# A 31-tap depthwise convolution on TensorE by 64x64 tiles in four positions

**Trace summary.** One profiled execution on the slowest core, in us unless ns is written; L12 is line 12 of the kernel. 1 busy time (PEld: TensorE's weight loads), 2 busy tenths in 40 slices (PEclk: granted clock), 3 DMA queues, 4 the chain that ended last, 5 costly groups with the idle time before them and its releaser, 6 DMA issues.

```text
span 1628.5 us, 25118 instructions
## 1 busy us (share of the span) xinstructions
PE 1595.0 (98%) x9804; PEld 1371.8 (84%) x9804; DVE 1209.4 (74%) x1174; ACT 982.1 (60%) x1053; POOL 105.3 (6%) x106
## 2 busy tenths in 40 slices
PE   8999999999999999999999999999999999999998
PEld 6868999998878888888888888888887998889997
DVE  5986554465558988888989889898897857765554
ACT  4245434464547787877778787877876554445443
POOL 1012000000017000000000000000211000000000
PEclk9999999999989999999999999999999999999999
DMA  9405545542229899898989989898997540145450
GB/s 339 158 1 220 188 175 207 182 156 105 104 107 387 337 387 424 334 417 334 420 359 392 407 347 419 335 418 347 400 377 294 179 145 3 45 165 207 177 186 26
DMA packets 53498, 415.59 MB, mean 255 GB/s; under 512 B 6456, under 2 KB 6928, under 8 KB 12208
## 3 DMA queue, kind: packets, MB, share of 16 engines
q1 hardware_dynamic: 49872, 403.45, 63.2%
q0 software_dynamic: 3552, 11.09, 2.2%
HBM read 406.08 MB, written 8.44 MB: 255 GB/s over the span
## 4 chain that ended last, share of the span: by engine, by line
PE 88%; DVE 9%; issue 1%; ACT 1%; DMA 0%; DVEq 0%; SPq 0%; ACTq 0%
PE ps L2019 26%; PE ps L2021 26%; PE ps L2020 26%; DVE big L1798 2%; DVE f L1798 2%; PE ps L2515 2%; PE ps L2371 1%; PE ps L2093 1%; PE ps L2004 1%; PE ps L2077 0%; PE ps L2362 0%; PE ps L2310 0%; PE ps L866 0%; ACT h_t L756 0%; DMA x_t<-in_x 0%
## 5 line engine op out<-in xcount | busy, mean ns | idle before, releaser
L1059 DVE TENSOR_TENSOR wl<-raw,wh 128x2048 fp32r<-128x2048 f32 x194 | 444.1, 2292 | 61.0 <-ACT wh L1054 58.4
L2019 PE MATMUL ps<-wh,f_r 128*128 128x512 f32 x1152 | 455.4, 395 | 0.0
L2020 PE MATMUL ps<-wl,f_r 128*128 128x512 f32 x1152 | 449.3, 390 | 0.0
L1054 ACT ACTIVATE wh<-raw 128x2048 fp32r<-128x2048 f32 x192 | 368.3, 1918 | 98.7 <-PE ps L2021 55.3
L2021 PE MATMUL ps<-wh,f_r 128*128 128x512 f32 x1088 | 424.6, 390 | 0.0
L2019 PEld LDWEIGHTS ps<-wh,f_r 128*128 128x128 f32 x1152 | 217.1, 188 | 44.5 <-issue 0.5
L2020 PEld LDWEIGHTS ps<-wl,f_r 128*128 128x128 f32 x1152 | 217.1, 188 | 43.4
L2021 PEld LDWEIGHTS ps<-wh,f_r 128*128 128x128 f32 x1088 | 204.3, 188 | 43.5
L2019 PE MATMUL ps<-ht_t_r,wh 128*128 128x256 f32 x832 | 236.7, 284 | 1.2 <-DVE h_t_r L814 1.0
L2020 PE MATMUL ps<-h_t_r,wh 128*128 128x256 f32 x832 | 235.5, 283 | 0.0
L2021 PE MATMUL ps<-ht_t_r,wl 128*128 128x256 f32 x832 | 235.5, 283 | 0.0
(11 more groups left out here) (420 smaller groups left out, 1996.3 us busy)
## 6 DMA issues: line engine op xcount, KB each, us to landing
raw<-in_ws SPq DMA_DIRECT2D x195, 1024.0 KB, 10.9
raw<-in_ws SPq DMA_DIRECT2D x49, 2048.0 KB, 7.7
big<-in_ws SPq DMA_DIRECT2D x48, 1024.0 KB, 10.9
f<-in_ws SPq DMA_DIRECT2D x24, 1024.0 KB, 10.5
ring<-in_ws SPq DMA_DIRECT2D x4, 2048.0 KB, 17.3
items<-big SPq DMA_DIRECT2D x8, 512.0 KB, 13.6
gb<-in_gains SPq DMA_DIRECT2D x5, 512.0 KB, 14.2
ring<-in_ws SPq DMA_DIRECT2D x2, 1024.0 KB, 13.3
```

What stands on the lines that cost most here:

```text
L1054: nc.scalar.activation(half_of(wh, h % SPLIT), ring_half(h % HALVES), ACT.Copy).then_inc(S("high"), 1)
L1059: nc.vector.tensor_tensor(half_of(wl, h % SPLIT), ring_half(h % HALVES), half_of(wh, h % SPLIT).bitcast(F32), ALU.subtract).then_inc(S("sp ...
L2019: first = nc.tensor.matmul(bank, xh, h, start=start, stop=False)
L2020: nc.tensor.matmul(bank, xh, l, start=False, stop=False)
```

**Timings so far.**

| | us |
|---|---|
| median of 3 runs | 1629.04 |
| lowest and highest | 1628.84, 1630.88 |
| the profiled execution, its own time | 1630.31 |
| its span, first to last instruction | 1628.5 |
| PE busy | 1595.0 |
| DVE busy | 1209.4 |
| ACT busy | 982.1 |

**Task.**

```python
def conformer_conv(h, w_in, b_in, w_dw, b_dw, ln_g, ln_b, w_out, b_out):
    u = h @ w_in + b_in
    a, gate = jnp.split(u, 2, axis=-1)
    u = a * jax.nn.sigmoid(gate)
    u = lax.conv_general_dilated(
        u, w_dw[:, None, :].astype(u.dtype),
        window_strides=(1,), padding=[(CONV_WIDTH - 1, 0)],
        dimension_numbers=("NWC", "WIO", "NWC"),
        feature_group_count=D_MODEL) + b_dw
    u = layer_norm(u, ln_g, ln_b)
    u = jax.nn.silu(u)
    return u @ w_out + b_out
```

**Change tried.** PE now takes each tap by 64x64 tiles. A diagonal matrix of 128 weights is kept as 64 columns: rows 0 to 63 hold one diagonal block, rows 64 to 127 the other. A tap is two products of 64x64 with 256 columns. For the even ones of a group's list (k even) the upper half of the channels goes to the upper half of the bank `("cv", i)`, and the lower half to the lower. For the odd ones the halves are crossed, and go to a second bank, `("cw", i)`. So the four positions of the array are used in turn. At the end ACT copies the second bank to SBUF (`crossed`), and PE multiplies it with `SWAP`, a 128x128 matrix that exchanges the halves, onto the first bank (`uncross`), one group behind the tap products. ACT's order becomes: copy of cw 4, copy of cw 5, result of group 4, copy of cw 7, result of group 5.

ACT makes 86 diagonals of 128x64 and not 64 of 128x128; four more small instructions make `UNIT2` and `SWAP`. `SHARED` goes from 2 to 24, so DVE does 7 taps of group 7, and PE 24. Three names are added to the plan of the banks, which moves every later name of `pre` by three banks: `("T", 1, 0)` to `("T", 1, 3)` come to lie in banks 1 to 4, and `("ff", 0)` in bank 1. The plan of `post` starts anew and stays as it was.

```diff
-SHARED = 2
+SHARED = 24
...
         for i in CONV_PE + (DC - 1,):
             pre.add(("cv", i))
+            pre.add(("cw", i))
...
-        DIAG = ([f1[:, t * P:(t + 1) * P] for t in range(16)] + [h_t[:, t * P:(t + 1) * P] for t in range(16)]
-                + [big[:, 8192 - (t + 1) * P:8192 - t * P] for t in range(30)]
-                + [ring[:, 3 * UNIT + t * P:3 * UNIT + (t + 1) * P] for t in range(SHARED)])
+        DIAG = [t[:, k * CHUNK:(k + 1) * CHUNK] for t in (f1, h_t) for k in range(32)]
+        DIAG += [big[:, 8192 - (k + 1) * CHUNK:8192 - k * CHUNK] for k in range(2 * TAPS + SHARED - len(DIAG))]
+        CW = {i: big[:, 5120 + k * SEQ:5120 + (k + 1) * SEQ] for k, i in enumerate(CONV_PE + (DC - 1,))}
+        SWAP = big[:, 5888:5888 + P]
+        UNIT2 = big[:, 6016:6016 + CHUNK]
...
+                    for k in range(2):
+                        part, cut = slice(k * CHUNK, (k + 1) * CHUNK), slice((1 - k) * CHUNK, (2 - k) * CHUNK)
+                        ch(nc.scalar.activation(UNIT2[part], C("ident")[part, part], ACT.Copy))
+                        ch(nc.scalar.activation(SWAP[:, part], C("ident")[:, cut], ACT.Copy))
                 for n in range(i * per, min((i + 1) * per, len(DIAG))):
                     w = VEC["w_dw"] + TAP_OF[n][1] * DC + TAP_OF[n][0]
-                    nc.scalar.activation(DIAG[n], C("ident"), ACT.Copy, scale=vec[:, w:w + 1]).then_inc(S("diag"), 1)
-            for i in CONV_PE:
+                    nc.scalar.activation(DIAG[n], UNIT2, ACT.Copy, scale=vec[:, w:w + 1]).then_inc(S("diag"), 1)
+            def crossed(i):
+                bank = filled(act, pre, ("cw", i))
+                let_go(pre, ("cw", i), nc.scalar.activation(CW[i], bank[:, 0:SEQ], ACT.Copy))
+
+            crossed(CONV_PE[0])
+            for i, after in zip(CONV_PE, CONV_PE[1:] + (DC - 1,)):
+                crossed(after)
                 bank = filled(act, pre, ("cv", i))
...
+            def uncross(i):
+                b, k = pre.at[("cw", i)]
+                pe.wait_ge(pre.free[b], k + 1)
+                ins = nc.tensor.matmul(ps[pre.at[("cv", i)][0]][:, 0:SEQ], SWAP, CW[i], start=False, stop=True)
+                closed(pre, ("cv", i), ins)
+
+            last = None
             for i in CONV_PE + (DC - 1,):
                 bank = opened(pe, pre, ("cv", i))
+                other = opened(pe, pre, ("cw", i))
                 mine = [n for n in range(len(TAP_OF)) if TAP_OF[n][0] == i]
                 pe.wait_ge(S("glu"), i + 1)
                 pe.wait_ge(S("diag"), mine[-1] + 1)
-                for n in mine:
+                for k, n in enumerate(mine):
                     t = TAP_OF[n][1]
-                    ins = nc.tensor.matmul(bank[:, 0:SEQ], DIAG[n], U[:, i, t:t + SEQ], start=(n == mine[0]), stop=(n == mine[-1]))
-                    if n == mine[0]:
-                        pay(ins)
-                closed(pre, ("cv", i), ins)
+                    for r in range(2):
+                        src = slice(r * CHUNK, (r + 1) * CHUNK)
+                        dst = src if k % 2 == 0 else slice((1 - r) * CHUNK, (2 - r) * CHUNK)
+                        ins = nc.tensor.matmul((bank, other)[k % 2][dst, 0:SEQ], DIAG[n][src], U[src, i, t:t + SEQ], start=(k < 2),
+                                               stop=(k % 2 == 1 and k >= len(mine) - 2))
+                        if n == mine[0] and r == 0:
+                            pay(ins)
+                closed(pre, ("cw", i), ins)
+                if last is not None:
+                    uncross(last)
+                last = i
+            uncross(last)
```

More of the change, by code:

```diff
@@ L403, in build @@
         SIG = f2[:, SEQ:3 * SEQ].rearrange("p (b s) -> p b s", b=2)
-        DIAG = ([f1[:, t * P:(t + 1) * P] for t in range(16)] + [h_t[:, t * P:(t + 1) * P] for t in range(16)]
-                + [big[:, 8192 - (t + 1) * P:8192 - t * P] for t in range(30)]
-                + [ring[:, 3 * UNIT + t * P:3 * UNIT + (t + 1) * P] for t in range(SHARED)])
+        DIAG = [t[:, k * CHUNK:(k + 1) * CHUNK] for t in (f1, h_t) for k in range(32)]
[3 more added lines that the diff above has]
+        UNIT2 = big[:, 6016:6016 + CHUNK]
         TAP_OF = [(i, t) for i in CONV_PE for t in range(TAPS)] + [(DC - 1, t) for t in range(TAPS - SHARED, TAPS)]
-        assert DC * (UPAD + SEQ) + 30 * P <= 8192 and len(DIAG) == len(TAP_OF)
+        assert DC * (UPAD + SEQ) <= 5120 and 6080 + (len(DIAG) - 64) * CHUNK <= 8192 and len(DIAG) == len(TAP_OF)
         QZS = [t.rearrange("p (h s) -> p h s", s=SEQ) for t in (big[:, 4096:8192], g1[:, :])]
```

**After the run.** New time over old: 1.0036, so close to no change.

| | median us | lowest, highest | runs |
|---|---|---|---|
| before | 1630.43 | 1627.45, 1633.70 | 15 |
| changed | 1635.57 | 1631.44, 1640.24 | 15 |

The ratio is 1.0036, with a 95% interval of 1.0026 to 1.0047: 5.9 us slower (4.2 to 7.7). The medians of the table differ by 5.1 us. The forecast was 4.8 us slower. The spread goes with the clock: over its 15 runs the changed kernel's mean granted clock went from 0.987 to 0.995, and the profiled execution, 1631.44, was the fastest of the 15 and had the highest clock.

A forecast was written before the change was run, and what follows sets the result against it. PE carries 88% of the chain, with DVE setting the convolution's end; -2.1 (convolution) + 1.7 (clock in it) + 3.5 (bank) + 1.7 (clock behind it) = +4.8 us on 1629.04, so 1633.8, range 1628.4 to 1637.5.

The forecast's parts named there:

- The tiles: Tap products on PE: four 64x64 tiles run at once, 55.5 ns per instruction; rival of two at once, chance 0.10.
- The turn of four with 64 columns: Profile row used to size the tiles: twelve starts in four positions take 0.18 us, 15 ns each.
- What stands behind group 7: End of convolution: copy, swap, hk and eight sums follow group 7 on PE, so the gain is 2.1 us, not 8.7.
- The clock in the first gap: PE idle 5.5 us before group 7: a half-clock spell of 3.4 us follows, costing 1.7 us; bounds nothing and 3.7.
- The bank: Before the FFN, keep_busy waits for DVE to release bank 4: first product 3.75 us later, 3.5 us net.
- The clock behind it: After the FFN gap, half clock costs 1.7 us more; clock falling in both gaps had 0.42, first alone 0.28.
- the spell at 440: Profile row taken to size the clock cost: 3.4 us at 1.2 GHz under full work, costing 1.7 us.
- the start of the program: Upper bound for a clock spell: after idle time it ends within 7.4 us, a cost of 3.7.
- a case in which spells further on vanish: Half-clock spells at 440 and after don't occur: up to 9.8 us come off, 1624.0; chance 0.07.
- a sign of being wrong: The forecast is wrong if time from the FFN's start to the program's end changes by over 2 us.
- The sum: Whole kernel: four terms add to +4.8 us, 1633.8 on the footing of the median 1629.04.

The follow-up runs named there:

- the changed order: Changed kernel with banks by name; PE does group 5's swap, hk and six mean sums before group 7, 24 shared taps: ratio 0.9965 to the kernel before.
- banks put back: Changed kernel with hk, mu and var given banks 7, 3 and 4, so later names lie as before: ratio 0.9993 to the kernel before.
- the fill: Changed kernel with banks by name, plus six idle PE products in the gap ahead of group 7: ratio 0.9979 to the kernel before.
- the gap filled: Changed kernel with six idle 128x512 PE products in the gap between groups 5 and 7, banks as changed: ratio 1.0018 to the kernel before.
- the second trace of the changed kernel: Changed kernel, unaltered, run again beside the shifted plan and the two-tap form: ratio 1.0038 to the kernel before, +6.2 us.
- the second gap filled: Changed kernel with four idle 128x512 products in bank 5 before the keep_busy ahead of the FFN: ratio 1.0018 to the kernel before.
- the moved plan: Kernel before with only its bank plan moved on by three before hk, run in two sets: ratios 1.0023 and 1.0024 to the kernel before.
- the one with the taps in another order: Changed kernel with group 4's half-keeping taps first, then the crossing ones; group 5 unchanged: one run, 1631.24 us, no ratio.

**Why the prediction was right, point by point.**

**The tiles.** Forecast 55.5 ns for an instruction, measured (84.15 - 70.19) / 248 = 56.3. The turn of four with 64 columns was the right row to take. The order of the products is what makes it, as shown above.

**What stands behind group 7.** Forecast: the mean at 100.5 at full clock and 102.3 at half, 0.3 us short of the kernel before. Measured 102.57, in a trace that lies 0.4 us late from the input product on (14.84 against 14.41); the gain is 0.4 us. That the work of PE comes out of DVE's shade is shown by the changed order, which takes the same tiles and the same taps and gains 4.6 us over the changed kernel with its banks put back; 2.3 of these the fill gave too (-1.1 and -3.4), which leaves 2.3 for the order, and the traces give it 3.0 (11.0 and 8.0 above).

**The clock in the first gap.** Forecast a spell of 3.4 us that costs 1.7. In the trace 1.24 + 2.00 + 0.20 = 3.4 us at half, of them about 3.1 with PE at work; with the gap filled group 7 is 1.5 us quicker. That the size was met is in part luck. In the trace with the banks put back the spell went on to 95, and group 7 took 7.75 us and not 6.9; in the second trace of the changed kernel itself 6.8 us were at half, and group 7 took 7.0. So the size differs from execution to execution.

**The bank.** Forecast a wait of 3.65 us, measured 3.67; the first product 3.75 late, measured 3.76. The step was right. Its 3.5 us net are shown too: with the second gap filled, attention comes 3.5 us later than before, counted from the last transposes (269.0 and 265.5).

**The clock behind it.** This is the term that was mis-sized. Forecast 1.7 us with a chance of a half. The trace has 1.64 + 2.00 + 2.00 + 1.20 = 6.8 us at half, of them 6.0 with PE at work (145.22 to 151.2), and the 25th product lies 6.12 late where the wait explains 3.5: 2.6 us. The row taken was the spell at 440, of 3.4 us; the start of the program, up to 7.4 us, came closer, but nothing in the rows told which of the two to take. The clock fell in all six profiles that leave this gap open: both of the changed kernel, both of the moved plan, the one with the first gap filled and the one with the taps in another order. In five of them 6.8 us were at half; in the last, the one with the taps in another order (0.85, 0.50 and 0.79 over three stretches of 2 us from 144), 3.4 us, the size that was forecast. It didn't fall where the gap was filled. The chance of a half was too low. What decides between the two sizes stays open.

**What came back later.** The forecast had a case in which spells further on vanish. In part it is so. In the trace of before the clock was 0.83 from 440 to 450 and 0.66, 0.56 and 0.93 in the thirty microseconds from 470; in the trace after, those stretches had 1.00, 0.77, 0.89 and 1.00. That is why the profiled execution is only 1.1 us longer in its span though it is 6.1 us late at attention. Over all runs it is not so: in the second set the clock's part is 4.8 us larger, about what the two early spells explain, half of 3.4 + 6.8. The forecast also named a sign of being wrong: the time from the FFN's start to the program's end changes by over 2 us. In the traces laid side by side it does. From the first FFN product to the end of the span it is 1486.0 us before (142.55 to 1628.5) and 1483.3 after (146.31 to 1629.6), 2.7 less, and 5.0 less from the 25th product on; in the second trace of the changed kernel (147.37 to 1632.6) it is 0.7 less. So the forecast's picture, in which nothing changes behind the FFN, doesn't hold for the profiled execution. The total came out right since, by the mean clock, the later spells nearly balance over the runs. What places the later spells isn't settled. They differ between executions of one kernel, and the shifted plan (+3.8) and the plan put back (-7.0) don't give the same for the same wait; the difference is 3.2 us, or 0.8 to 5.6 with both intervals. I didn't find out whether the convolution's spell and the FFN's bear on one another.

**The sum.** -2.1 + 1.7 + 3.5 + 1.7 = 4.8 forecast; with what the trace of after shows, -2.1 + 1.7 + 3.5 + 2.6 = 5.7, and 5.9 and 6.2 measured. The absolute forecast, 1633.8, stood on a median of 3 runs; the 15 runs have theirs 1.4 us higher, which is most of the 1.8 us between 1633.8 and 1635.57.

**What to carry to other kernels.**

When one engine is relieved, list what the other does behind the hand-over point in its own queue before counting the gain: here 5 us of products that used to be hidden took most of 8.7, and moving six of the eight sums and what stood ahead of them into the new gap gave 3.0 us of it back. A plan that hands out buffers in turn is moved by every name put in; look for the first place where a name lands behind a late owner, even when the product that opens it does nothing useful. And a gap that opens on TensorE has a second price behind it: count the first microseconds after it at half pace, or fill it.

**What the runs showed that I had not expected.**

The order of the tile products decides between 108 and 56 ns for the same 64x64 products: the quick order is the one in which each row half changes its column half, and with it the bank, from product to product. A gap of 3.7 us behind short transposes cost 2.6 us of clock in the trace of the changed kernel, and one of 5.2 us behind full work 1.5 us there and 2.4 us with the banks put back (7.75 less 5.34). And 2 us of nothing at 1440 cost none in the trace of before, though with the banks put back the clock from 1436 on is 0.61, 0.50, 0.50 and 0.68 over four stretches of 2 us, so it is not the same in every execution. The same kernel's runs lie up to 9 us apart, and most of that goes with the granted clock: the times of the changed kernel have a standard deviation of 2.7 us, and 1.2 us once each run's clock's part is taken off.
